# ScalarE makes the first convolution tap from PSUM in the long tiles, and dependent steps become list entries of their own

### Which function is being tuned?

```python
def _causal_dwconv(u, buf, w, b):
    full = jnp.concatenate([buf.astype(u.dtype), u], axis=1)
    out = b + sum(full[:, t:t + L] * w[t] for t in range(CONV_W))   # CONV_W = 4
    return out, full[:, L:]
...
# layer 0
u = h @ w_in_even
z, xbc, dt_raw, rg_gate, rg_x = jnp.split(u, EVEN_SPLIT, axis=-1)
xbc = silu(_causal_dwconv(xbc, ...)); y_ssd = ssd(xbc, dt) ; y_ssd = rms_norm(y_ssd * silu(z))
xr = _causal_dwconv(rg_x, ...); r, i = sigmoid(xr @ wa + ba), sigmoid(xr @ wx + bx)
y_rg = rglru_scan(exp(log_a(r)), sqrt(1 - a^2) * i * xr) * gelu(rg_gate)
h = LN(alpha*h + concat(y_ssd, y_rg) @ w_out_even); h = LN(alpha*h + sqrelu(h @ w1) @ w2)
# layer 1: GLA and HGRN2 heads in place of the mixer, then the same two LN steps
```

### What was edited?

In the eight long tiles the convolution's first tap moves: ScalarE, after the copy to u, reads the bank again and writes scale * bank + bias to xc or xr, as a second entry `f`; VectorE keeps three multiply-adds, `b1`, `b2` and `conv`. The bank is free after `f`. The short tiles keep their four taps on VectorE.

Steps that depend on the one before them on the same engine, until now in one entry, are entries of their own, so that others can stand between them: the convolution taps, the SSD and GLA state updates (s2, c3), the dt chain, the RG-LRU gates and scan, c1, c5, and the Ln/Exp pairs of the normalisations on ScalarE. The lists of all engines and BANKS are new.

```diff
     if key == "act_cv":
-        return "e0 e" if last else "e"
+        return "e0 e" if last else "e | f"
     if key == "dve_cv":
-        return "a0 a1 a2 a3 b0 b1 b2 conv" if last else "b0 b1 b2 conv"
+        return "a0 b0 | a1 b1 | a2 b2 | a3 conv" if last else "b1 | b2 | conv"
...
     if key == "dve_s2":
-        return "c0 c" if last else "c0 c1 c2 c3 c4 c5 c6 c"
+        return "c0 c" if last else "c0 c1 | c2 c3 | c4 c5 | c6 c"
...
-        one = "g{0} | w{0} i{0} j{0} k{0} s{0} f{0} c{0}" if last else "g{0} | w{0} s{0} c{0}"
+        one = "g{0} | w{0} i{0} j{0} k{0} | s{0} | f{0} c{0}" if last else "g{0} | w{0} | s{0} | c{0}"
...
-    "act_rg1": "e0 | e1 | r0 | i0 | r1 | i1 | a0 q0 | a1 q1 | l0 | l1 | w0 | w",
+    "act_rg1": "e0 | e1 | r0 | i0 | r1 | i1 | a0 | q0 | a1 | q1 | l0 | l1 | w0 | w",
...
 ORDER = {
...
     "dve": """
-ld.0 ts.0.b cv.0 cv.1 sl.0 cv.2 sl.1 dt.0.tl cv.3 sl.2 dt.0.dx sl.3 cv.4 cv.5 sl.4 z.0 s1.0.m1 s1.0.xe sl.5 s1.0.m0 s2.0 s1.1.xe s3.0.i s3.0.y s1.1.m0
...
+ld.0 ts.0.b cv.0.b1 cv.0.b2 cv.1.b1 cv.1.b2 cv.0.conv cv.1.conv dt.0.la dt.0.b sl.0 dt.0.hi dt.0.r1 sl.1 dt.0.lo1 cv.2.b1 cv.3.b1 cv.2.b2 cv.3.b2
...
+        def conv_room(w, p, i):
+
+            if i < 2:
+                if 0 < p < 4:
+                    w.wait_ge(*at("dve_rg2", p - 1, 2, "g%d" % i))
+            elif i < 6:
+                w.wait_ge(*at("dve_sl", p, i - 2, "s"))
+            elif i < 14:
+                w.wait_ge(*at("pool_s3", p, i - 6, "a"))
+            elif i < 16:
+                w.wait_ge(*at("pe_s3", p, 7, "y"))
+            else:
+                w.wait_ge(*at("dve_rg2", p, (i - 16) // 2, "g%d" % (i % 2)))
...
-                    freed[b] = at("act_cv", p, i, "e")
+                    freed[b] = at("act_cv", p, i, "e" if last else "f")
...
+                elif kind == "cv" and part == "f":
+                    x = V["xc"][i % 2] if i < 12 else V["xr"][(i - 12) % 4]
+                    c = conv_channel(i)
+                    w.wait_ge(*at("pe_cv", p, i, "x"))
+                    conv_room(w, p, i)
+                    act(x[:, 0:n], ps(kind, p, i)[:, 0:n], AF.Identity, scale=pc("cw", 4 * c + 3), bias=pc("cb", c)).then_inc(me, 1)
...
+                    m = ("b0", "b1", "b2", "conv").index(part)
+                    if m == 0:
+                        w.wait_ge(*at("act_cv", p, i, "e"))
+                        w.wait_ge(*at("pool_cv", p, i, "h"))
+                        conv_room(w, p, i)
+                    elif m == 1 and not last:
+                        w.wait_ge(*at("act_cv", p, i, "e"))
+                        w.wait_ge(*at("act_cv", p, i, "f"))
+                        w.wait_ge(*at("pool_cv", p, i, "h"))
...
-                        ts(o, src(3), pc("cw", 4 * c + 3), ALU.mult, pc("cb", c), ALU.add).then_inc(me, 1)
-                        for m, j in enumerate((2, 1, 0)):
-                            w.wait_ge(*at("dve_cv", p, i, "%s%d" % (t, m)))
-                            stt(o, src(j), pc("cw", 4 * c + j), o, ALU.mult, ALU.add).then_inc(me, 1)
+                        if m == 0:
+                            ts(o, src(3), pc("cw", 4 * c + 3), ALU.mult, pc("cb", c), ALU.add).then_inc(me, 1)
+                        else:
+                            if last or m > 1:
+                                w.wait_ge(*at("dve_cv", p, i, "%s%d" % (t, m - 1)))
+                            stt(o, src(3 - m), pc("cw", 4 * c + 3 - m), o, ALU.mult, ALU.add).then_inc(me, 1)
```

More of the change, by code:

```diff
@@ new lines @@
+s2.6.b p1.15.r s2.7.eb gn.1.q0 z.7 cv.12.e p1.15.s cv.12.f cv.13.e rg1.0.e0 s2.7.b0 s2.7.b rg1.0.r0 gn.1.q1 cv.13.f gn.1.q2 rg1.0.e1 cv.14.e cv.14.f
+gn.1.q cv.15.e rg1.0.a0 rg1.0.q0 cv.15.f gn.1.l rg1.0.i0 cv.16.e rg1.1.e0 rg1.0.r1 rg1.0.i1 rg1.0.a1 gn.1.x rg1.0.q1 rg1.0.l0 cv.16.f rg1.0.w0
+rg1.1.i0 rg1.1.r1 rg1.1.e1 rg1.1.a1 rg1.1.q1 rg1.0.l1 rg1.1.r0 rg1.0.w rg1.2.e0 rg1.1.i1 rg1.1.l1 rg1.1.a0 rg1.1.w rg1.1.q0 p1.16 cv.17.e cv.17.f
+p1.17.r p1.18 p1.17.s cv.18.e cv.18.f p1.19.r rg1.1.l0 p1.19.s p1.20 rg1.2.r0 rg1.2.r1 p1.21.r p1.22 rg1.2.a0 p1.23.r p1.21.s p1.23.s rg1.2.a1
@@ new lines @@
+c3.8.b1 c3.8.b2 c3.8.b p1.26 c2.9 p1.27.r c0b.10.v c4.8 c3.9.b0 p1.28 p1.29.r p1.30 p1.31.r c0a.10.s c5.8.l c5.8.x c0a.10.l c3.9.b1 c3.9.b2 c3.9.b
+c0b.9.t0 c0b.11.v c4.9 c1.10.l c1.10.e1 c0b.10.t0 c1.10.e2 c5.9.l c5.9.x c0b.11.t0 c0a.11.s c0a.11.l c3.10.b0 c2.10 lsf.0 lsf.1 c1.11.e2 lsf.2
+c1.11.e1 lsf.3 c3.10.b1 c3.10.b2 c3.10.b c1.11.l c4.10 c2.11 c3.11.b0 lsf.4 lsf.5 c5.10.l c3.11.b1 c3.11.b2 c3.11.b c5.10.x c4.11 c5.11.l c5.11.x
+lsf.6 lsf.7 lnAf.0.t lnAf.0.l lnAf.0.e lr.0 lnBf.0 lnBf.1 lnBf.2 lnBf.3 lsm.0 lnBf.4 lnBf.5 lnBf.6 lnBf.7 c0a.0.q c0a.0.e c3.0.b c0a.0.k c0a.0.l
@@ new lines @@
+lnBm.1.m lnBm.2.m lnBm.3.m lnBm.4.d lnBm.5.d lnBm.6.d lnBm.7.d lnBm.4.m lnBm.5.m lnBm.6.m lnBm.7.m p1.0 p1.1.s p1.2 p1.3.s p1.4 p1.5.s p1.6 p1.7.s
+p1.8 p1.9.s p1.10 p1.11.s p1.12 p1.13.s p1.14 p1.15.s p2.0 p2.1 p1.16 p1.17.s p1.18 p1.19.s p1.20 p2.2 p1.21.s p1.22 p1.23.s p1.24 p1.25.s p1.26
+p1.27.s p2.3 p2.4 p2.5 p2.6 p1.28 p1.29.s p1.30 p1.31.s p2.7 p2.8 p2.9 p2.10 p2.11 p2.12 p2.13 p2.14 p2.15 lnBf.0.d lnAf.0 lnBf.1.d lnBf.2.d lnBf.3.d
+lnBf.4.d lnBf.5.d lnBf.6.d lnBf.0.m lnBf.1.m lnBf.2.m lnBf.3.m lnBf.4.m lnBf.5.m lnBf.7.d lnBf.6.m lnBf.7.m
@@ L598 @@
+wf.21 wf.22 wf.23 wf.24 wf.25 wf.26 wf.27 wf.28 wf.29 wf.30 wf.31 hs.0
 """,
@@ L1689, in act_program @@
                     act(V["eblS"][:, :], ps(kind, p, i, "e")[:, 0:16], AF.Exp, "et").then_inc(me, 1)
-                elif kind == "gn" and part != "x":
+                elif kind == "gn" and part[0] == "q":
                     k = ("q0", "q1", "q2", "q").index(part)
@@ L1695, in act_program @@
                     act(yT_of(p)[:, 4 * i + k, :], V["Y"][k][:, :], AF.Square).then_inc(me, 1)
-                elif kind == "gn":
+                elif kind == "gn" and part == "l":
                     w.wait_ge(*at("pe_gn", p, i, "s"))
@@ L1932, in act_program @@
                     dv = 256 if i < 4 else 128
-                    w.wait_ge(*at("pe_c5", p, i, "s"))
-                    q = back(p, i, 1)
-                    if q:
-                        w.wait_ge(*at("dve_c5", *q, "y"))
                     r = V["rs"][:, :]
-                    act(r, ps(kind, p, i)[:, 0:n], AF.Ln, "le", scale=1.0 / dv, bias=RMS_EPS).then_inc(me, 1)
-                    w.wait_ge(*at("act_c5", p, i, "l"))
-                    act(r, r, AF.Exp, "le", scale=-0.5).then_inc(me, 1)
+                    if part == "l":
+                        w.wait_ge(*at("pe_c5", p, i, "s"))
+                        q = back(p, i, 1)
+                        if q:
+                            w.wait_ge(*at("dve_c5", *q, "y"))
+                        act(r, ps(kind, p, i)[:, 0:n], AF.Ln, "le", scale=1.0 / dv, bias=RMS_EPS).then_inc(me, 1)
+                    else:
+                        w.wait_ge(*at("act_c5", p, i, "l"))
+                        act(r, r, AF.Exp, "le", scale=-0.5).then_inc(me, 1)
                 elif kind == "p1":
@@ new lines, in dve_program @@
+                    if part == "la":
+                        w.wait_ge(*at("act_dt", p, 0, "d"))
+                        if middle:
+                            w.wait_ge(*at("pe_s2", p - 1, 7, "u"))
+                            w.wait_ge(*at("dve_rg2", p - 1, 2, "c1"))
+                        ts(r[0:80, :], x[0:80, :], dc("a")[0:80], ALU.mult).then_inc(me, 1)
+                    elif part == "b":
+                        w.wait_ge(*at("dve_dt", p, 0, "la"))
+                        scan(bb[0:80, :], rst[0:80, :], r[0:80, :], 0.0).then_inc(me, 1)
+                    elif part == "hi":
+                        w.wait_ge(*at("dve_dt", p, 0, "b"))
+                        if middle:
+                            w.wait_ge(*at("pe_s1", p - 1, 7, "g0"))
+                            w.wait_ge(*at("pe_s1", p - 1, 7, "g1"))
+                            w.wait_ge(*at("pe_s2", p - 1, 7, "e"))
+                            w.wait_ge(*at("dve_rg2", p - 1, 2, "c0"))
+                        e.tensor_copy(out=bsp[0:80, :], in_=bb[0:80, :]).then_inc(me, 1)
+                    elif part == "r1":
+                        w.wait_ge(*at("dve_dt", p, 0, "hi"))
+                        tt(r[0:80, :], bb[0:80, :], bsp[0:80, :], ALU.subtract).then_inc(me, 1)
+                    elif part == "lo1":
+                        w.wait_ge(*at("dve_dt", p, 0, "r1"))
+                        e.tensor_copy(out=bsp[32:64, :], in_=r[32:64, :]).then_inc(me, 1)
+                        e.tensor_copy(out=nbsp[64:80, :], in_=r[64:80, :]).then_inc(me, 1)
+                    elif part == "lo2":
+                        w.wait_ge(*at("dve_dt", p, 0, "lo1"))
+                        tt(r[64:80, :], r[64:80, :], nbsp[64:80, :], ALU.subtract).then_inc(me, 1)
+                    elif part == "lo":
+                        w.wait_ge(*at("dve_dt", p, 0, "lo2"))
+                        e.tensor_copy(out=bsp[64:80, :], in_=r[64:80, :]).then_inc(me, 1)
+                    elif part == "neg":
```

(113 more changed lines are left out.)

920 lines of the change are left out of this document (448 added, 472 removed), and 34 rows, old and new, of tables (BANKS, FIXED).

### What does the profiler show before the change?

How to read it: one execution, slowest core, us unless ns; L and a number is a source line. 1 busy time by engine, 2 the same in 40 slices (tenths; PEclk the granted TensorE clock), 3 DMA queues, 4 the chain that set the end, 5 groups by cost and what they waited for, 6 DMA issues and landing times.

```text
span 2599.9 us, 51201 instructions; the slowest of 8 cores (2570.8 to 2600.1 us)
## 1 busy us (share of the span) xinstructions
PE 2321.9 (89%) x14844; PEld 1233.3 (47%) x14844; DVE 1814.8 (70%) x3323; ACT 1602.7 (62%) x2913; POOL 807.2 (31%) x1010
## 2 busy tenths in 40 slices
PE   5757898999888999799999999999999999979976
PEld 2423443444334544345566555545554555445555
DVE  5986997687668777976697556666567666666562
ACT  3474665454866476437699567657586686566652
POOL 2363245222443244443222102120122011165540
PEclk8878999999999999699999999999999999989988
DMA  8766699999899999888647743444444534588987
GB/s 163 184 144 179 137 192 188 199 214 180 174 240 169 212 196 228 243 243 270 190 153 244 250 140 138 140 144 163 143 152 136 191 140 128 162 280 287 303 274 236
DMA packets 123421, 503.78 MB, mean 194 GB/s; under 512 B 13824, under 2 KB 14352, under 8 KB 113936
## 3 DMA queue, kind: packets, MB, share of 16 engines
q1 hardware_dynamic: 101808, 420.04, 50.4%
q0 software_dynamic: 21344, 80.48, 21.7%
HBM read 505.24 MB, written 111.35 MB: 237 GB/s over the span
## 4 chain that ended last, share of the span: by engine, by line
PE 53%; DVE 16%; DMA 13%; issue 9%; ACT 5%; POOL 3%; DVEq 1%; SPq 0%; ACTq 0%; POOLq 0%
PE bank L1199 53%; DMA wf_s<-wbf 6%; DVE xc L1970 4%; DVE h L1970 2%; DMA wm_s<-wbf 1%; DMA hbx_s<-hin 1%; DVE xc L1967 1%; ACT L1544 1%; DMA gh_s<-Sng 1%; DVE h L1962 1%; DMA hbx_s<-hsp 1%; DVE Sx L1970 1%; DMA wm_s<-wts 1%; DMA Sng<-st_gh 1%; DVEq L715 1%
## 5 line engine op out<-in xcount | busy, mean ns | idle before, releaser
L1199 PE MATMUL bank<-hbx_s,wm_s 128*128 128x512 bf16 (+1 forms) x3040 | 625.7, 355 | 38.3 <-DMA wm_s<-wts 24.7
L1199 PE MATMUL bank<-hbm_s,wf_s 128*128 128x512 bf16 (+1 forms) x2560 | 519.8, 357 | 41.7 <-DMA wf_s<-wbf 18.6
L1199 PE MATMUL bank<-hid_s,wf_s 128*128 128x512 bf16 (+1 forms) x2560 | 502.8, 352 | 17.9 <-DMA wf_s<-wbf 11.4
L1199 PEld LDWEIGHTS bank<-hbx_s,wm_s 128*128 128x128 bf16 x3040 | 280.0, 100 | 315.3 <-issue 62.0
L1544 ACT ACT_TABLE_LOAD x266 | 341.3, 1283 | 68.8 <-PE bank L1199 33.3
L1199 PEld LDWEIGHTS bank<-hbm_s,wf_s 128*128 128x128 bf16 x2560 | 235.7, 101 | 277.7 <-issue 65.7
L1199 PEld LDWEIGHTS bank<-hid_s,wf_s 128*128 128x128 bf16 x2560 | 232.3, 99 | 257.0 <-issue 35.6
L1199 PE MATMUL bank<-yT_s,wm_s 128*128 128x512 bf16 (+1 forms) x1280 | 253.5, 358 | 29.4 <-POOL yT_s L2383 23.8
L1546 ACT ACTIVATE rl<-bank 128x512 f32<-128x512 f32 (+1 forms) x320 | 165.8, 533 | 180.9 <-PE bank L1199 168.9
L1962 DVE TENSOR_TENSOR hid_s<-bank,rl 128x512 bf16<-128x512 f32 (+1 forms) x256 | 147.4, 591 | 143.0 <-ACT rl L1546 139.8
L1970 DVE SCALAR_TENSOR_TENSOR xc<-u,pcol_s,xc 128x512 f32<-128x512 f32 (+2 forms) x288 | 190.5, 661 | 31.6 <-DVE xc L1970 1.4
(11 more groups left out here) (270 smaller groups left out, 4025.7 us busy)
## 6 DMA issues: line engine op xcount, KB each, us to landing
wf_s<-wbf SPq DMA_DIRECT2D x288, 512.0 KB, 6.2
wm_s<-wbf SPq DMA_DIRECT2D x284, 512.0 KB, 6.2
wbf<-wts POOLq DMA_DIRECT2D x68, 512.0 KB, 16.2
wf_s<-wts POOLq DMA_DIRECT2D x32, 512.0 KB, 11.8
wbf<-wf_s SPq DMA_DIRECT2D x32, 512.0 KB, 11.5
wm_s<-wts POOLq DMA_DIRECT2D x26, 512.0 KB, 10.3
wbf<-wm_s SPq DMA_DIRECT2D x26, 512.0 KB, 9.2
h<-hin SPq DMA_DIRECT2D x4, 2048.0 KB, 12.3
```

What stands on the lines that cost most here:

```text
L1199: return e.matmul(out, lhsT=lhsT, rhs=rhs, start=start, stop=stop)
```

### What were the times without the change?

| | |
|---|---|
| time, median of 3 runs | 2603.9 us (2600.14 to 2610.43) |
| profiled execution: its time | 2602.5 us |
| profiled execution: span of the core read (core 2) | 2600.1 us; cores 2570.8 to 2600.1 |
| mean granted TensorE clock of the cores | 0.953 to 0.961 |
| busy: PE / DVE / ACT / POOL | 89% / 70% / 62% / 31% |
| ACT table loads | 266, 341.3 us |
| chain that ended last | PE 53%, DVE 16%, DMA 13%, issue 9%, ACT 5%, POOL 3% |

### What did the forecast say?

TensorE's work was taken as the floor, its idle time in layer 0 as what can be won. From 2604 us, 18 us behind VectorE and 5 us of clock and gates came off: 2581 us, between 2545 and 2618 us.

### What happened to the run time?

The kernel now needs 1.7% more time.

The changed kernel is slower: the ratio to the kernel before is 1.017, with a 95% interval of 1.0119 to 1.022. It took 2650.2 and 2652.2 us, beside 2607.2 us in the median for the kernel before; the profiled one took 2652.2 us. (Its two other runs, at 2840 and 2876 us, had one die at a granted clock of about 0.85 and are left out, as in all comparisons here.)

The account below looks back on a forecast made before the run.

Parts of the forecast that it names:

- What bounds the kernel: Layer 0, first 1250 us: TensorE's work sets the floor; its idle time, 97 us from 250 to 1250 us, can be won.
- The relief of VectorE: Layer 0 convolutions: 57 us of first taps leave VectorE, interleaving fills most of 26 us of waits; about 75 us gained.
- The price on ScalarE: Layer 0: ScalarE pays 80 evictions with scale and bias at 692 ns, 55 us, on an engine that has room.
- What reaches the end: Half of TensorE's 37 us idle behind VectorE, 18 us, plus some 5 us of faster clock and shorter gates.
- The named way to slower: Bank held until ScalarE's second pass, late xc buffer blocking its list, table runs broken: 20 us net lost, 2624 us; slower 0.21.

### Why the prediction of a faster kernel was wrong

The prediction was 2581 us, 23 us faster; the kernel came out 1.7% slower, at about 2651 us, outside its range. The main cause is the new lists, that is the new order of all engines with its finer entries and bank numbers: with them, and the first tap back on VectorE, the kernel took 1.020 of before (1.0168 to 1.0235).

**What bounds the kernel.** It was said that TensorE's work sets the floor and that its idle time in layer 0 is what can be won. That holds in the main: the changed kernel had fallen 62 us behind by 1228 us, near the end of layer 0. Of these 16 us had come back by 1547 us, and 9 us were lost again after 2079 us. Two readings were a little off: VectorE's busy share in the stretches of layer 0 is 76 to 81% and not 74 to 80%, ScalarE's 51 to 64% and not 53 to 64%. Nothing hangs on them.

**The relief of VectorE.** It was put at 75 us, 57 us for the taps and the rest from interleaving. Both terms came: VectorE's busy time fell by 22.5 us (1814.8 to 1792.3) with the new lists alone and by 53 us more (to 1739.3) with the tap. The pauses between dependent taps went too, from about 25 us to at most 9 us. What the sum left out are new waits. A first tap on another engine is one more thing to wait for: VectorE's idle time ahead of the long taps rose from 63.5 to 73.2 us, 44 us of it waiting for ScalarE's taps. With the old lists and only the tap moved, made from u in SBUF, the kernel ran at 0.9998 of before (0.9982 to 1.0015), and there VectorE waited 83 us for ScalarE's taps in the SSD blocks. So in the old lists the tap was worth nothing measurable.

**The price on ScalarE.** 55 us were forecast, from an eviction that took 692 ns; the taps took 780 ns each, 62 us. That eviction has a constant as its scale, while the tap takes scale and bias both from columns, and in the kernel before an activation with both from columns took 807 ns from SBUF, beside 719 ns for one with the bias alone. The term was mis-sized by 7 us, on an engine that had the room.

**What reaches the end.** 18 us from VectorE and 5 us from clock and gates were forecast. By 496 us the changed kernel was 26 us ahead, which is that size, but this is in part luck. With the tap back on VectorE the new lists were 13 us ahead at the same point of the work, and the tap alone, in the old lists, was 7 us behind: by this about half of the lead came from the lists and half from the tap within them. All of it was gone again by 757 us.

**The step that failed** was unspoken: the new lists were taken as a carrier for the finer entries that could only fill gaps, and their price was put at nothing without a reason. They lose in two places.

First, GpSimd's 68 copies of layer 1's weights to bf16 stand in bursts where tile 1's MLP draws its weights. Weight loads that land in 4.2 us in the median with no copies took 13.5 us in the kernel before, and 18.2 us in the changed one, with a longest of 34 and 42 us over all cores. TensorE waited 46 us for weights between 500 and 800 us where it had waited 8 us, and its granted clock in the stretch from 496 to 757 us was 0.90 where it had been 0.99 for the same work. Moving these copies alone, in the kernel before, to where the changed kernel has them made it slower by 1.6% (1.0104 to 1.0218). Moving them back in the changed kernel left it at 1.011 of before (1.0071 to 1.0147), 0.6% lower, with intervals that overlap. There the waits between 500 and 800 us fell to 22 us, but some 20 us of new ones came up between 250 and 500 us: the old points don't fit the new lists either. The Trainium skill, "DMA: Bandwidth & Descriptors", section "Issuing engines are not separate DMA queues", says that transfers started by different engines run on the same 16 DMA engines and interleave. The traces agree: the copies are GpSimd's, the loads SyncE's, and the loads' time to landing falls from 18.2 to 4.2 us when the copies go.

Second, the lists lengthen the stretches in which TensorE has no MLP work: 82 us for 59 between tile 1's and tile 2's MLP, and at the next transition the granted clock is 0.62 for 0.83. TensorE stands there in many short waits, mostly for ScalarE and VectorE: over this part of the work (37 us lost) it waits 72 us for results of the other engines, where it had waited 35 us. With the copies left out of both kernels the changed one is still 1.3% slower (0.9955 against 0.9831; 0.8% by the mean span of cores 0 to 3 alone). That this comes with the new lists and not with the tap is shown: with the tap back on VectorE these waits were 73 us, and with the tap in the old lists 33 us. Whether the order, the finer entries or the bank numbers do it, and which entries, is open.

The two don't add up: 1.6% for the copies in the old lists and 1.3% for the lists without copies would be 2.9%, and the changed kernel lost 1.7%. A kernel that is late in one place may wait less in the next; that wasn't tested.

**The named way to slower** was ScalarE holding the bank and blocking its own list, and more table loads. ScalarE did stand ahead of its taps until their buffer was free (22.5 us for GpSimd's Y), and there are 5 more table loads (271 for 266, 6.4 us), as many without the tap. But the new lists without the tap lost as much as the changed kernel, 1.020 beside 1.017, so it isn't the cause. The hold of the bank in the old lists was not run.

The rows to see it in were at hand: in the trace before, the DMA share of 0.97 for 500 to 750 us said that the DMA engines had the least room of all in that stretch, and the copies had 68 issues at 16.2 us to landing.

### What carries over to other kernels?

When all lists are made anew with a change, the new order is a change of its own, and here it was the larger one: run the old order with the new operation, and the new order with the old one, before crediting either. Where the DMA share of a stretch is as high as here (0.97), background transfers (here weights for later) are part of the schedule and have to be kept away from the phase that streams its operands, even though no computation of that phase waits for them. A lead is no gain yet: here 26 us at 496 us were lost again in the next 260 us. And an operation moved to another engine brings a wait for that engine, which has to stand in the sum beside its price.

### What did the runs show that was not expected?

- Halving 32 loads in the changed kernel left TensorE's wait for them at 33 us: a 256 KB load was waited for 22.5 us. What was in flight ahead of these loads had more to do with their time than their size.
- The 68 copies cost the kernel before 1.7% in all (0.9831 without them, 0.9779 to 0.9882), though no computation of layer 0 uses one.
- A 128x512 activation in f32 costs more with each operand that comes from a column. With neither from a column it took 594 ns from PSUM. With the scale a constant and the bias a column it took 692 ns from PSUM and 719 ns from SBUF; with both from columns 780 ns from PSUM and 807 ns (809 ns for the tap made from u) from SBUF.
